# One streaming-encoder layer on eight cores: two weight splits and the gates' sigmoid change places in their queues

## What was changed

VectorE: after the low part of the last pooled group it splits the units u 3,0 and u 3,1 before it takes the low parts of the heads' columns. ScalarE: after the high parts of the heads' columns it rounds units 0 and 1 of `b` 0, copies `u` 1 out of its bank, rounds units 2 and 3 of `b` 0, and then takes the sigmoid of the 128x2048 gates. Before, it took the sigmoid right behind the heads' columns, and rounded the four units ahead of the copy.

```diff
-            def take(dst, *job, step, scale=1.0):
-                finished(*step)
+            def take(dst, *job, step, scale=1.0, ahead=None):
+                finished(*step, ahead=ahead)
                 A(dst, PS[BANK[job][0]], ACT.Copy, scale=scale).then_inc(bank_free[BANK[job][0]], 1)
...
             for i in range(2):
                 columns_high(PTH[:, 4 * i:4 * i + 4, :], "heads", i, scale=GSUB[:, 0:1])
+            high_for("b", 0, 1, ahead=0)
+            take(NAT[0][:, HALF:], "u", 1, step=("u", 3, 1), ahead=0)
+            high_for("b", 0, 3, ahead=0)
             for j in range(4):
                 act.wait_ge(*in_sbuf("gate", j))
             A(GATE[:], GATE[:], ACT.Sigmoid).then_inc(gate_done, 1)
-            take(NAT[0][:, HALF:], "u", 1, step=("u", 3, 1))
             for i in range(2):
                 columns_high(AH[0][:, 4 * i:4 * i + 4, :], "u cols", i)
...
             ck_low(1, ahead=0)
             pooled_low(V, dve, 3)
+            for j in range(2):
+                split_for("u", 3, j, ahead=0)
             for i in range(2):
                 ks = slice(4 * i, 4 * i + 4)
                 columns_low(PTH[:, ks, :], PTL[:, ks, :], "heads", i, scale=GSUB[:, 0:1])
```

## The computation

```python
xn = rmsnorm(h, norm_mix_g)
proj = xn @ w_in                                   # u, q, k, v
y_a = multiscale_pool(u, w_group, pool_scale) @ w_a_proj   # windowed mean, per-group linear map, scale
y_b = diff_attention(q, k, v, ...) @ w_b_proj      # 8 heads, per-head RMSNorm
gates = sigmoid(xn @ w_gate + b_gate)              # g_a, g_b
h = h + (g_a * y_a + g_b * y_b) @ w_out
h = h + cross_attention(rmsnorm(h), rmsnorm(mem), w_cq, w_ckv, w_co)
h = h + square(relu(rmsnorm(h) @ w_ff1)) @ w_ff2
return rmsnorm(h, final_norm_g)
```

## The kernel as it stood

| | before |
|---|---|
| time, median of 3 runs | 504.99 us (504.6 to 523.77) |
| the profiled execution | 505.24 us, span 503.4 us (core 1) |
| spans of the eight cores | 500.1 to 503.4 us |
| busy, share of the span | TensorE 96%, VectorE 73%, ScalarE 56%, GpSimd 18% |
| 290 to 300 us, busy | TensorE 8.90, VectorE 9.07, ScalarE 9.97 |
| 300 to 310 us, busy | TensorE 9.78, VectorE 8.93, ScalarE 9.50 |
| 310 to 320 us, busy | TensorE 9.74, VectorE 9.90, ScalarE 8.31 |
| 320 to 340 us, busy | TensorE 19.98, VectorE 17.30, ScalarE 12.01 |
| granted TensorE clock, 260 to 340 us | 1.00 |

### Its profile

One profiled execution on the slowest core, in us unless ns is written; L12 is line 12 of the kernel. 1 busy time (PEld: TensorE's weight loads), 2 busy tenths in 40 slices (PEclk: granted clock), 3 DMA queues, 4 the chain that ended last, 5 costly groups with the idle time before them and its releaser, 6 DMA issues.

```text
span 503.4 us, 7224 instructions; the slowest of 8 cores (500.1 to 503.4 us)
## 1 busy us (share of the span) xinstructions
PE 484.3 (96%) x2794; PEld 420.4 (84%) x2794; DVE 366.6 (73%) x459; ACT 282.2 (56%) x408; POOL 88.3 (18%) x66
## 2 busy tenths in 40 slices
PE   3989999999999999999999999999999999999994
PEld 2879788799888998799989987789888878888883
DVE  3769887792567605770189989989786599988983
ACT  3570653321433123742256798576776479998772
POOL 1204423360232512250131100000100010000110
PEclk9999999999999999999999999999999999999998
DMA  7996409711439216392079999999989799999961
GB/s 198 327 260 169 132 3 286 202 55 43 90 119 264 72 43 172 67 275 72 1 191 292 300 289 333 294 330 312 347 265 305 216 349 294 309 297 323 322 232 42
DMA packets 64644, 106.88 MB, mean 212 GB/s; under 512 B 3513, under 2 KB 25402, under 8 KB 64354
## 3 DMA queue, kind: packets, MB, share of 16 engines
q1 hardware_dynamic: 63026, 103.98, 67.4%
q10 hardware_dynamic: 1584, 2.45, 1.3%
HBM read 103.75 MB, written 2.66 MB: 211 GB/s over the span
## 4 chain that ended last, share of the span: by engine, by line
PE 78%; DVE 13%; issue 5%; ACT 1%; DMA 1%; POOL 1%; POOLq 0%; SPq 0%; DVEq 0%; ACTq 0%
PE bank L916 21%; PE bank L918 20%; PE bank L917 20%; DVE w_lo L1710 8%; PE transpose_banks L941 4%; PE bank L1000 2%; PE score_banks L985 1%; PE score_banks L984 1%; PE score_banks L916 1%; PE score_banks L918 1%; PE score_banks L917 1%; PE transpose_banks L916 1%; PE transpose_banks L917 1%; PE transpose_banks L918 1%; DMA w_raw<-in_w_in 1%
## 5 line engine op out<-in xcount | busy, mean ns | idle before, releaser
L1710 DVE TENSOR_TENSOR w_lo<-w_raw,w_hi 128x1024 fp32r<-128x1024 f32 x168 | 204.4, 1259 | 4.7 <-ACT w_hi L1340 3.6
L1340 ACT ACTIVATE w_hi<-w_raw 128x1024 fp32r<-128x1024 f32 x128 | 128.4, 1052 | 16.9 <-DMA w_raw<-in_w_ff 6.6
L916 PE MATMUL bank<-w_hi,x_t_hi 128*128 128x256 f32 (+1 forms) x256 | 77.4, 302 | 1.3 <-DVE w_lo L1710 1.3
L918 PE MATMUL bank<-w_hi,x_t_lo 128*128 128x256 f32 (+1 forms) x256 | 76.4, 299 | 0.0
L917 PE MATMUL bank<-w_lo,x_t_hi 128*128 128x256 f32 (+1 forms) x256 | 76.4, 298 | 0.0
L836 POOL TENSOR_SCALAR w_hi<-w_raw 128x1024 fp32r<-128x1024 f32 x36 | 47.6, 1330 | 103.9 <-PE bank L918 84.4
L916 PE MATMUL bank<-x_t_hi,w_hi 128*128 128x512 f32 x128 | 51.6, 403 | 8.9 <-DVE x_t_lo L1769 8.6
L1849 DVE CUSTOM_DVE_ANT_0 scores<-score_banks,bias_tile 128x1024 f32<-128x1024 f32 x16 | 19.6, 1225 | 51.1 <-PE score_banks L985 50.6
L916 PEld LDWEIGHTS bank<-w_hi,x_t_hi 128*128 128x128 f32 x256 | 49.5, 193 | 3.2 <-DVE w_lo L1710 1.8
L917 PEld LDWEIGHTS bank<-w_lo,x_t_hi 128*128 128x128 f32 x256 | 49.5, 193 | 1.4
L918 PEld LDWEIGHTS bank<-w_hi,x_t_lo 128*128 128x128 f32 x256 | 49.5, 193 | 1.3
(11 more groups left out here) (226 smaller groups left out, 981.8 us busy)
## 6 DMA issues: line engine op xcount, KB each, us to landing
w_raw<-in_w_ff SPq DMA_DIRECT2D x64, 512.0 KB, 13.3
w_raw<-in_w_in SPq DMA_DIRECT2D x30, 512.0 KB, 10.9
w_raw<-in_w_gate SPq DMA_DIRECT2D x16, 512.0 KB, 10.0
w_raw<-in_w_ckv SPq DMA_DIRECT2D x16, 512.0 KB, 12.5
bias_tile<-row_scratch SPq DMA_DIRECT2D x8, 512.0 KB, 6.2
w_raw<-in_w_b_proj SPq DMA_DIRECT2D x8, 512.0 KB, 12.7
w_raw<-in_w_a_proj SPq DMA_DIRECT2D x8, 512.0 KB, 11.8
w_raw<-in_w_out SPq DMA_DIRECT2D x8, 512.0 KB, 14.6
```

The costliest lines, as they stand in the source:

```text
L916: mm(acc, ah, bh, start=start, stop=False)
L918: return mm(acc, al, bh, start=False, stop=stop)
L1340: A(WH[slot][:], WR[RAW[high][0]][:], ACT.Copy).then_inc(w_hi_act, 1)
L1710: V.tensor_tensor(WL[slot][:], WR[RAW[split][0]][:], WH[slot][:].bitcast(F32), ALU.subtract).then_inc(w_lo, 1)
```

## Expected

TensorE was taken to bound the kernel, keeping step with the two splitting engines from 285 to 317 us. The sum +4.1 - 1.1 = +3.0 us, perhaps 0.2 us recovered later, gave 507.8 us, range 505.4 to 509.4 us.

## Timing with the edit

New time over old: 1.0434, so slower.

| | before | after |
|---|---|---|
| median of 4 executions | 514.38 us (504.60 to 524.82) | 527.55 us (526.74 to 564.15) |
| the profiled execution | 505.24 us, span 503.4 us | 527.43 us, span 525.6 us |
| spans of its cores | 500.1 to 503.4 us | 504.2 to 507.1 us on cores 2 to 5, 523.6 to 525.6 us on the others |
| busy share of the span | TensorE 96%, VectorE 73%, ScalarE 56% | TensorE 96%, VectorE 69%, ScalarE 53% |

The ratio of after to before is 1.0434, with a 95% interval of 1.0401 to 1.0467: 4.3% slower. The comparison leaves out the two executions of before at 523.77 and 524.82 us, as disturbed by a lower clock, while all four of after had two or more cores at a lower clock, so the ratio holds the cost of that clock too.

A forecast was written before the change was run, and what follows sets the result against it.

The forecast's parts named there:

- TensorE loses its 0.9 us wait for unit u 3,0: Splitting u 3,0 ahead of the heads' columns removes about 1.1 us; `u` 1 ends near 296.2 instead of 297.3 us.
- The sigmoid behind the four roundings delays the first `mix`: ScalarE's later sigmoid moves `mix` 0 from 303.9 to near 307.0 us; TensorE, done with `b` 0, stands about 4 us.
- Little comes back: After `mix` 0 starts, VectorE is busy 9.9 of 10 us and TensorE nearly all; perhaps 0.2 us is recovered later.
- the sum's silent one, that the clock stays at 1.00: Never stated in the prediction: its sum, +4.1 - 1.1 = +3.0 us, has no term for a change of TensorE's clock.
- The theory that the standstill brings it: Follow-up theory: TensorE's standstill ahead of `mix` 0 brings the 0.81 clock; with two passes, 524 to 528 us was expected.

## Review

### Why the prediction was right about the kernel and wrong about the time

The prediction was 507.8 us, with 505.4 to 509.4 us as its range, 3 us over the kernel before. The measured median was 527.55 us. The main cause of that outcome is TensorE's clock: in each of the four executions at least one pair of cores had a mean granted clock of 0.94 or less. In the profiled one, four cores ran about 160 us at a granted clock of 0.81, which costs about 19 us (cores of 504.2 to 507.1 us without it, of 523.6 to 525.6 us with it). The order of the engines' work, which is what the change alters, costs 3.2 us: measured again on another chip, the changed kernel took 508.5 us beside 505.3 us of the kernel before in executions in which no core had the clock of 0.81, a ratio of 1.0059 with an interval of 1.0037 to 1.0081.

**TensorE loses its 0.9 us wait for unit u 3,0: right in the trace, not seen in the time.** The forecast took 1.1 us off for it. In the changed kernel the wait is gone. But with VectorE's two splits moved and nothing else, the kernel took 505.65 us beside 505.48 us: a wait of 0.8 us had moved on to the first unit of `b` 0, whose rounding was still behind the sigmoid. And with ScalarE's part of the change alone, which keeps the wait for u 3,0, two executions without the clock of 0.81 took 508.13 and 508.23 us, no more than the 508.5 us of the whole change. No run shows that the 1.1 us came back, but with two such executions of the one kernel and three of the other, on two chips, a part of it could be hidden.

**The sigmoid behind the four roundings delays the first `mix`: right, and well sized.** Forecast was that TensorE is done with `b` 0 near 302.9 us and `mix` 0 starts near 307.0 us, a standstill (TensorE idle) of about 4 us. On core 0 of the profile after, which came to this stretch 0.6 us earlier than the core that the forecast was read from, it was 302.2 and 305.9 us, a standstill of 3.7 us on all eight cores. The chain was the forecast one: the copy of `u` 1 waits for `u` 1's end, then two roundings, 3.2 us of table load and sigmoid, two roundings, the high part, the low part, the split.

**Little comes back: right.** The terms were +4.1 for the standstill and -1.1 for the removed wait. Measured, TensorE's waits for splits went from 1.3 to 3.9 us in this stretch, +2.6 us, and where no core had the clock of 0.81 the time rose by 3.2 us. The 0.6 us between have a source that the sum did not name: behind the standstill the granted clock fell to 0.50, where a 256-column matmul of `mix` starts every 0.21 us instead of every 0.12 us. In an execution of the changed kernel without 0.81, cores at 0.50 for some 7 us took up to 1.1 us longer from the start of `mix` 0 to the transposes near 335 us than the kernel before does, and cores at 0.50 for some 3 us at most 0.1 us longer. So it is in part luck that +3.0 us came so near: the waits were 0.4 us less than forecast, and the fall to 0.50 made up for it. With a standstill of 3.8 us put into the kernel before, by two needless passes over the gates, the time rose by 3.7 us, and with one pass (a standstill of 1.9 us) by 1.2 us.

**The step that failed is the sum's silent one, that the clock stays at 1.00.** The sum ended at "+4.1 - 1.1 = +3.0 us" and went by a table with a granted clock of 1.00. It had no term for either fall, and gave no reason for leaving them out. The fall to 0.50 cost 1.1 us at most. The stretch at 0.81 cost about 19 us, six times the whole forecast, and the times of before already held its sign: 523.77 us among 504.6 and 504.99 us is a step of the same size, and the forecast, with a chance of 0.02 for slower by over 2%, passed it over.

**Is the 0.81 the change's doing?** The theory that the standstill brings it was tested and did not hold as stated: with the same standstill and none of the change it came in 0 of 7 executions on one chip; in one profile of the changed kernel it lay from 50 to 210 us, ahead of any instruction that the change moves (the first of them near 309 us); and on another chip it came in 4 of 7 executions of the change and in 8 of 18 of the kernel before. Both kernels are subject to it, at a rate that differs between chips (2 of 28 executions of the kernel before on one, 8 of 18 on another). Taken over all measurements in which the change itself was run, kernels with the standstill had it more often (21 of 30 executions against 17 of 40), mostly by those on one chip (9 of 11 against 2 of 7). What sets it off, no run shows. So the 3.2 us are shown to be the change's, and the 19 us are shown to be possible without it; whether the change raises their odds is open.

### What to carry to other kernels

An operation on an in-order queue that nobody needs for a while belongs where its engine would otherwise wait: here the sigmoid's 3.2 us had been nearly free while ScalarE could not yet round the next weights, and both later places made TensorE stand, 3.7 us ahead of `mix` 0 (the change) or, with the sigmoid put behind both high parts of "u cols", 2.3 us ahead of `b` 1. Removing a wait of TensorE pays nothing if the unit behind it is not ready, and even a wait that is gone from the trace is to be looked for in the time. And before a difference of 4% is put down to an edit, read the spans and clocks of all cores of every execution, not the median: a step that some cores take and others do not is to be priced apart, and counted in the kernel before as well.

### What the runs showed of the hardware that was not expected

- The clock of 0.81 came in a stretch of about 160 us in both profiles that have it (319 to 480 us in one, about 50 to 210 us in the other), and it takes neighbouring cores in pairs: 0 and 1, 2 and 3, 4 and 5, or 6 and 7. In all 39 executions with 0.81 whose cores are listed, both cores of a pair had it or neither; in 26 of them it was one pair alone. In two executions of the kernel before, of 568 us each, all four cores of one die had mean clocks of 0.812 to 0.831, so it lasted nearly the whole span there.
- A core's time went up in steps of about 19 us: about 505, 524, 543 and 562 us stand side by side in one execution of the changed kernel (564.15 us), with mean clocks of 0.993, 0.935, 0.878 and 0.832.
- TensorE's clock fell to 0.50 in or just behind the standstill, on some cores only and for different times, though all stood for 3.7 us: in the first profile of the changed kernel it was at 0.50 for some 7 us on core 0 and never on cores 4 and 5. Around a standstill of 1.9 us, made in the kernel before by one needless pass over the gates, it fell on cores 0, 4, 6 and 7 (mean clock 0.993) and not on the rest (0.997 or more).
- Some 3 us at 0.50 cost a core 0.1 us or nothing, and some 7 us cost it 0.7 to 1.1 us, read over the 28.6 us behind the start of `mix` 0 in the changed kernel. `mix` itself took 5.2 us on core 0 at 0.50 and 3.5 us on core 4 at 1.00 (first profile of the changed kernel), so a part of it was made up behind `mix`.
